# Where the delta rule's inverse gets its turned base: from TensorE's turn, or from the symmetric key product on VectorE

## The chip, the cores and the metric

One Trainium2 chip, of which the kernel uses one core. The time is that of one execution on the device, in microseconds (us). Before: 3284.41 us, the median of 3 runs (3278.21 to 3286.32). One execution was also recorded by the hardware profiler, and all rows come from it. PE is TensorE (PEld its weight loads), DVE is VectorE, ACT is ScalarE, POOL is GpSimd, SP is SyncE.

## The reference, cut to what matters

The program computes a block of two attention layers and then a second block (a gated delta rule beside latent attention, and a mixture of experts), all in float32. The change lies in the gated delta rule, which runs over 8 heads, forwards and backwards, first over 256 context rows and then over 512 token rows, in chunks of 64 rows. For one chunk of one head:

```
m     = where(strict, (k * beta) @ k.T * decay, 0)     # row i is scaled by beta[i]
t_inv = inverse of (I + m), lower triangular
u     = t_inv @ (v * beta)
w     = t_inv @ (k * beta * exp(g))
qk    = where(incl, q @ k.T * decay, 0)
then, chunk after chunk, with the state S:
v_new = u - w @ S
o     = (q * exp(g)) @ S + qk @ v_new
S     = S * chunk_decay + (k * exp(g_last - g)).T @ v_new
```

## The kernel before, in words

`delta_net` (L2506) runs in two parts. The setup (L2510 to L2614) makes the gates: the decays' logarithms `g`, `beta`, their sums `cum` and exponentials, with four small products on TensorE (L2604, L2606), and turns the values into rows.

The second part is `chain(hg)` (L2647), once for heads 0 to 3 (head group 0) and once for heads 4 to 7 (group 1). Each chain has a program for each of four engines (`run_tensor`, `run_gpsimd`, `run_scalar`, `run_vector`), written with `yield`; `in_turn` takes the two groups' programs of an engine step by step, group 0 first, so that the order of the work on each engine is fixed by where the yields stand. Between the engines there are only semaphores. Both programs run over 12 batches: 6 tiles of 128 rows (two chunks, one in each half of the partitions) forwards, then 6 backwards; tiles 0 and 1 are context (`t < TC`) and give no output.

A batch of a group goes so:
- TensorE sums the decays over the rows (L2691, into bank 1), multiplies keys by keys and for token tiles also queries by keys (L2699 or L2702, into bank 2, queries in its lower half), and turns the keys (L2705).
- VectorE subtracts `cum` and the mask of the decays (L2819, L2820), after which ScalarE takes the exponential (L2791) and copies the turned keys (L2795). VectorE then makes `m_all`, the key products by `beta` (L2822), and from it the base of the inverse, identity minus level 1 (L2825, L2826), and `qk_turned` (L2829).
- TensorE turns the base by 8 small products (L2713, 16 instructions in a group), and VectorE copies the turned base out of bank 0 (L2832).
- POOL waits until `m_all` of both groups stands, and then makes the five level masks (L2774) and, between them, the scaled rows (L2776, L2779, L2781).
- Five levels follow (block sizes 2 to 32). In each, TensorE makes the level product (L2684, 16 instructions in a group), ScalarE copies it (L2805), TensorE makes two products of it into the lower halves of banks 2 and 1 (32 instructions), and VectorE takes them off the turned inverse (L2839) and off the inverse (L2843). The last level multiplies by the decays (L2846).
- Then come `u` and `w` (L2733), and for each of the two chunks the state's products (L2745 to L2757) and VectorE's update of the state (L2860) and, for token tiles, of the output (L2867 to L2871).

`step(dve, ...)` is an instruction followed by a wait for its own end on the same engine. The tiles lie in rooms that are named in the profile by the buffer they are in: group 0's mostly in `v_channels`, group 1's in `weight_ring`; `banks` is PSUM.

Of the kernel before, what the change touches and what calls it, by code (L numbers as in the profile page):

```python
# [13 lines left out]
P = 128  # L14
# [1222 lines left out]
def second_constant_parts():  # L1237
    i = np.arange(P)
    row, col = i[:, None], i[None, :]
    same = (row // CHUNK) == (col // CHUNK)  # L1240
    parts = {}

    for d, before in (("f", col < row), ("b", col > row)):
        incl = same & (before | (row == col))
        parts["tri_" + d] = (incl.T) * 1.0
        parts["tri_half_" + d] = own_half((incl.T) * 1.0)
        parts["decay_t_" + d] = own_half(np.where(incl.T, 0.0, -NEG))
    parts["same"] = same * 1.0
    parts["half0"] = (row < CHUNK) * np.ones((1, P))
    parts["half1"] = (row >= CHUNK) * np.ones((1, P))  # L1250
    parts["ident_half"] = own_half(np.eye(P))
    s = 1
    while s < CHUNK:
        pair = (row // (2 * s)) == (col // (2 * s))
        level = (pair & (row % (2 * s) >= s) & (col % (2 * s) < s)) * 1.0
        parts[f"level_f{s}"] = own_half(level)
        parts[f"level_b{s}"] = own_half(level.T)
        s *= 2
    return spread(parts)
# [1246 lines left out]
def delta_net(kit, qk, v_tok, v_groups, small, s_park, al, dt, scratch, o):  # L2506
# [8 lines left out]
    with ExitStack() as st:  # L2515
# [9 lines left out]
        beg = sb("beta_exp_cum", [P, 2, TA, H])  # L2525
        chunk_decay = sb("chunk_decay", [P, 2, 2, TA, H])
        asked = kit.counter("softplus_asked", 3)
        given = kit.counter("softplus_given", 3)
        summed = kit.counter("cum_summed", 1)
        W = 2 * TA * H  # L2530
# [30 lines left out]
        def vector(dve):  # L2561
# [13 lines left out]
            step(dve, nc.vector.tensor_tensor(flat(egl), kit.ps[:, 1, 0:W], flat(cum), ALU.subtract))  # L2575
            dve.sem_inc(asked.sem, 1)
# [5 lines left out]
        def scalar(act):  # L2582
            astep = kit.act_step
            for r in range(2):
                astep(act, nc.scalar.activation(beta[:, r, :, :], ab[:, :, 16 + 8 * r:24 + 8 * r], ACT.Sigmoid))
# [13 lines left out]
        def tensor(pe):  # L2599
# [3 lines left out]
            for r, d in enumerate("fb"):  # L2603
                nc.tensor.matmul(kit.ps[:, 0, r * TA * H:(r + 1) * TA * H], kit.part("tri_" + d), g[:, r, :, :].rearrange("p t h -> p (t h)"), start=True, stop=True)  # L2604
            for b, name in ((1, "same"), (2, "half0"), (3, "half1")):
# [8 lines left out]
        halved = ("cum_rows", "decay", "m_all", "m_even", "m_odd", "t_inv", "t_inv_turned", "z_level", "qk_turned")  # L2614
# [31 lines left out]
        def chain(hg):  # L2646
# [6 lines left out]
            k_turned, trig_ready, cum_ready, prods, shifted, exps, m_ready, t_turned, t_ready = (  # L2653
                sig(n) for n in ("k_turned", "trig_ready", "cum_rows_ready", "kk_ready", "shifted", "decays_ready", "m_ready", "t_turned", "t_ready"))
# [25 lines left out]
            def run_tensor(pe):  # L2680
# [6 lines left out]
                for b, (r, t, new) in enumerate(batches):  # L2687
# [22 lines left out]
                    pe.wait_ge(t_ready.sem, t_ready(b + 1))  # L2710
                    for h in range(4):
                        for o in HALVES:
                            ins = nc.tensor.matmul(lower(0)[o, h, :], T["t_inv"][o, h, :], kit.part("ident_half")[o, :], start=True, stop=True, tile_position=(o.start, o.start))  # L2713
                    ins.then_inc(t_turned.sem, 1)
                    yield
                    for i, s in enumerate(LEVELS):
# [6 lines left out]
                        if i:  # L2723
                            pe.wait_ge(t_inv_next.sem, t_inv_next(4 * b + i))
                        quadrants(lower(2), T["t_inv"], T["z_level"]).then_inc(dt_sum.sem, 1)
# [36 lines left out]
            def run_gpsimd(pool):  # L2762
                for b, (r, t, new) in enumerate(batches):
# [3 lines left out]
                    nc.gpsimd.tensor_tensor(T["cum_rows"], mask4("tri_half_" + d), bc(g, r, t, CHUNK), ALU.mult).then_inc(trig_ready.sem, 1)  # L2767
                    yield
# [18 lines left out]
            def run_scalar(act):  # L2787
                for b, (r, t, new) in enumerate(batches):
                    yield
                    act.wait_ge(shifted.sem, shifted(b + 1))  # L2790
                    nc.scalar.activation(T["decay"], T["decay"], ACT.Exp).then_inc(exps.sem, 1)  # L2791
# [3 lines left out]
                    nc.scalar.activation(T["k_rows"], bank(0), ACT.Copy).then_inc(k_ready.sem, 1)  # L2795
                    yield
# [17 lines left out]
            def run_vector(dve):  # L2814
                for b, (r, t, new) in enumerate(batches):
                    d = "fb"[r]
                    yield
                    dve.wait_ge(cum_ready.sem, cum_ready(b + 1))
                    step(dve, nc.vector.tensor_tensor(T["decay"], lower(1), bc(cum, r, t, CHUNK), ALU.subtract))  # L2819
                    nc.vector.tensor_tensor(T["decay"], T["decay"], mask4("decay_t_" + d), ALU.subtract).then_inc(shifted.sem, 1)  # L2820
                    dve.wait_ge(prods.sem, prods(b + 1))
                    ins = nc.vector.tensor_tensor(T["m_all"], upper(2) if t >= TC else lower(2), bc(beta, r, t, CHUNK), ALU.mult)  # L2822
                    ins.then_inc(m_ready.sem, 1)
                    dve.wait_ge(m_ready.sem, m_ready(b + 1))
                    step(dve, nc.vector.tensor_tensor(T["t_inv"], T["m_all"], mask4(f"level_{d}1"), ALU.mult))  # L2825
# [7 lines left out]
                    yield  # L2833
                    tt = T["t_inv_turned"]
# [1009 lines left out]
```

## Time and profile before

| | |
|---|---|
| median of the runs | 3284.41 us |
| profiled execution, its span | 3284.9 us |
| TensorE busy over the span | 91% |
| VectorE, ScalarE, POOL | 38%, 20%, 8% |
| the chains of the delta rule | 1457 to 1950 us |
| granted clock over the span | 0.957 |

The span is that of one profiled execution from its first to its last instruction; the page gives no other time for that execution. Engine shares are means over stages with different limits; the delta rule's chains are about 15% of the span. The granted clock is 1.00 at 2.4 GHz and 0.50 at 1.2 GHz.

### The profile page before, as it was taken

The page shows a single profiled execution, that of the slowest core. Times are in us where ns is not written, and L with a number is a line of the kernel's source. Part 1 is how long each engine was busy: PE and PEld are TensorE (multiplying, and loading weights), DVE is VectorE, ACT ScalarE, POOL GpSimd, SP SyncE. Part 2 cuts the span into 40 slices and gives each one's busy share as a digit, 9 for nine tenths or more (in the row PEclk, how much of TensorE's full clock was granted, in tenths as well). Part 3 has the DMA queues.
Part 4 walks back from the last instruction along what each step waited for, and adds up shares of the span by engine and source line. Part 5 has one row for each costly group of instructions (what it writes and reads, how often), then busy time and mean ns, then how long its engine had stood idle before and what let it go on. Part 6 is the DMA issues. An engine that isn't in the chain of part 4 may idle for free. (4 is left out here: it accounts for less than half of the span.)

```text
span 3284.9 us, 43635 instructions
## 1 busy us (share of the span) xinstructions
PE 2999.6 (91%) x18685; PEld 1772.0 (54%) x18685; DVE 1235.7 (38%) x2364; ACT 648.4 (20%) x1444; POOL 250.2 (8%) x347
## 2 busy tenths in 40 slices
PE   6999998999898899999999979799999799999998
PEld 3434663456675555568888864366444444444443
DVE  1052451384443399425555546643001401111111
ACT  2111331011332355122112111532000100000000
POOL 0000110000010000013333310100000000000000
PEclk9999998998879899999999989899999799999999
DMA  7431013240001411000000021301321279999998
GB/s 259 153 133 46 1 52 97 89 78 27 1 1 65 152 52 51 12 29 3 2 2 2 2 88 69 115 1 68 146 76 51 88 322 427 427 427 426 427 427 361
DMA packets 130593, 431.68 MB, mean 131 GB/s; under 512 B 28978, under 2 KB 40502, under 8 KB 102621
## 3 DMA queue, kind: packets, MB, share of 16 engines
q1 hardware_dynamic: 130402, 428.89, 33.7%
q8 instruction: 149, 2.44, 0.3%
q14 instruction: 42, 0.34, 0.0%
HBM read 418.21 MB, written 10.66 MB: 131 GB/s over the span
## 5 line engine op out<-in xcount | busy, mean ns | idle before, releaser
L333 PE MATMUL banks<-weight_ring,rows_turned 128*128 128x512 f32 (+1 forms) x1576 | 679.7, 592 | 34.5 <-DMA weight_ring<-in_w_in 16.6
L333 PEld LDWEIGHTS banks<-weight_ring,rows_turned 128*128 128x128 f32 x1576 | 300.2, 196 | 406.7 <-issue 391.5
L2411 PE MATMUL banks<-rows_turned,weight_ring 128*128 128x256 f32 (+1 forms) x768 | 253.5, 490 | 1.8 <-PEq L1364 1.5
L2411 PEld LDWEIGHTS banks<-rows_turned,weight_ring 128*128 128x128 f32 x768 | 147.6, 192 | 101.0 <-issue 85.9
L3664 PE MATMUL banks<-weight_ring,chosen_turned 128*64 128x512 f32 (+1 forms) x696 | 174.3, 558 | 10.0 <-DMA weight_ring<-in_w_up 6.5
L3664 PE MATMUL banks<-expert_weights_early,chosen_turned 128*64 128x512 f32 (+1 forms) x672 | 169.3, 558 | 11.0 <-DMA expert_weights_early<-in_w_up 7.4
L1432 PE MATMUL banks<-weight_ring,mix_turned 128*128 128x512 f32 x320 | 138.8, 594 | 3.9 <-DMA weight_ring<-in_l_w_out 2.2
L3766 DVE TENSOR_TENSOR hidden<-hidden,banks 128x512 f32<-128x512 f32 (+1 forms) x24 | 14.0, 638 | 324.4 <-PE banks L3664 324.4
L2684 PE MATMUL banks<-v_channels 64*64 64x64 f32 (+1 forms) x2880 | 120.6, 231 | 0.7
L2684 PE MATMUL banks<-weight_ring 64*64 64x64 f32 (+1 forms) x2880 | 115.7, 226 | 0.4
L3664 PEld LDWEIGHTS banks<-weight_ring,chosen_turned 128*64 128x64 f32 x696 | 62.5, 137 | 97.4 <-issue 93.8
L333 PE MATMUL banks<-weight_ring,branch_turned 128*128 128x512 f32 x256 | 112.8, 594 | 1.9 <-PE banks L333 1.1
L3664 PEld LDWEIGHTS banks<-expert_weights_early,chosen_turned 128*64 128x64 f32 x672 | 60.8, 137 | 94.6 <-issue 90.9
L2684 PEld LDWEIGHTS banks<-v_channels 64*64 64x64 f32 x2880 | 105.2, 142 | 8.3 <-ACT v_channels L2805 5.7
L1432 PEld LDWEIGHTS banks<-weight_ring,mix_turned 128*128 128x128 f32 x320 | 60.3, 190 | 80.2 <-issue 77.6
L2684 PEld LDWEIGHTS banks<-weight_ring 64*64 64x64 f32 x2880 | 102.2, 138 | 1.7 <-issue 0.8
L3701 PE MATMUL banks<-expert_weights_early,hidden_turned 128*64 128x512 f32 x320 | 88.3, 596 | 10.6 <-issue 10.4
L3701 PE MATMUL banks<-weight_ring,hidden_turned 128*64 128x512 f32 x308 | 86.7, 595 | 10.4 <-issue 10.4
L2951 DVE TENSOR_TENSOR branch_gates<-branch_gates,banks 128x512 f32<-128x512 f32 x16 | 11.0, 687 | 217.1 <-PE banks L333 217.1
L1994 DVE SCALAR_TENSOR_TENSOR conv_output<-conv_input,conv_w_turned,conv_output 128x512 f32<-128x512 f32 x120 | 82.2, 747 | 1.0
L3769 DVE TENSOR_TENSOR expert_out<-banks,modulation_rows 128x512 f32<-128x512 f32 x16 | 10.3, 686 | 187.0 <-PE banks L3701 187.0
L2483 DVE RECIPROCAL conv_room<-conv_room 128x770 f32<-128x770 f32 x16 | 79.3, 4958 | 0.0
(550 smaller groups left out, 4378.3 us busy)
## 6 DMA issues: line engine op xcount, KB each, us to landing
weight_ring<-in_w_gate SPq DMA_DIRECT2D x29, 1408.0 KB, 17.6
weight_ring<-in_w_up SPq DMA_DIRECT2D x29, 1408.0 KB, 15.1
expert_weights_early<-in_w_gate SPq DMA_DIRECT2D x28, 1408.0 KB, 18.9
expert_weights_early<-in_w_up SPq DMA_DIRECT2D x28, 1408.0 KB, 15.6
expert_weights_early<-in_w_down SPq DMA_DIRECT2D x36, 1024.0 KB, 17.3
weight_ring<-in_w_down SPq DMA_DIRECT2D x35, 1024.0 KB, 17.4
weight_ring<-in_l_w_in SPq DMA_DIRECT2D x15, 2048.0 KB, 8.5
weight_ring<-in_w_in SPq DMA_DIRECT2D x13, 2048.0 KB, 7.8
```

The costliest lines, as they stand in the source:

```text
L333: ins = kit.nc.tensor.matmul(self.bank(u), lhsT, rhs, start=(k == 0), stop=(k == nk - 1))
L1432: ins = nc.tensor.matmul(kit.ps[:, u % R, 0:nn], mixT[:, k0 + j, t * P:(t + 1) * P], w[:, j, :], start=(c == 0 and j == 0), stop=(done == ...
L1994: ins = nc.vector.scalar_tensor_tensor(conv_y[:, f, :], src, cwT[:, f, tap:tap + 1], conv_y[:, f, :], ALU.mult, ALU.add)
L2411: ins = nc.tensor.matmul(kit.ps[:, bank(u), 0:n], w[:, k, f * P:(f + 1) * P], hT[:, k, h0:h0 + n], start=(k == 0), stop=(k == KD - 1))
L2483: step(dve, nc.vector.reciprocal(s, s))
L2684: ins = nc.tensor.matmul(out[o, h, :], lhsT[o, h, :], rhs[o, h, :], start=True, stop=True, tile_position=(o.start, o.start))
L2951: ins = nc.vector.tensor_tensor(dst, dst, psum, ALU.mult)
L3664: ins = nc.tensor.matmul(kit.ps[64 * s:64 * s + 64, 3 * mat + i, 0:nn], xe[:, p % 2, k0 + j, s * CAP:(s + 1) * CAP], w[s][:, j, n0:n0 + nn ...
L3701: ins = nc.tensor.matmul(kit.ps[64 * s:64 * s + 64, 6 + b, :], hidT[:, f0 + j, 64 * s:64 * s + 64], w[s][:, j, b * 512:(b + 1) * 512], sta ...
L3766: nc.vector.tensor_tensor(h, h, kit.ps[:, 3 + i, 0:nn], ALU.mult).then_inc(hid_ready.sem, 1)
L3769: nc.vector.tensor_tensor(ye[:, p % 2, b * 512:(b + 1) * 512], kit.ps[:, 6 + b, :], rows[:, 1, b * 512:(b + 1) * 512], ALU.mult).then_inc( ...
```

## The change

The key product is symmetric, so the turned base (column i scaled by `beta[i]`) can be made from it directly, without turning: in level 1 each column i has one row beside the diagonal, its pair i xor 1, so on the row's partition the factor needed is the `beta` of the pair's row.

- Setup: a constant `swap_pairs`, a product of it with `beta` on TensorE, and `pair_beta` = minus that on VectorE.
- POOL makes `base_mask`, the turned level-1 mask by `pair_beta`, right after the sums' rows (L2767) of a batch.
- VectorE's work at a batch's head is in another order: `m_all`, then the turned base (the key product by `base_mask`, plus the identity), then the base, and only then the two subtractions of the decays. `qk_turned` comes one step later. Seven operations a group take the place of six, and the copy of the turned base is gone.
- ScalarE copies the turned keys first and takes the exponential of the decays after it.
- TensorE's products for the turn are gone. The first level's second product (into bank 2) waits for the base and for `qk_turned` to have been read.

```diff
@@ setup
+    parts["swap_pairs"] = (col == (row ^ 1)) * 1.0
+            step(dve, nc.vector.tensor_scalar(flat(pair_beta), kit.ps[:, 0, W:2 * W], -1.0, None, ALU.mult))
+            pe.wait_ge(betas.sem, betas(1))
+            nc.tensor.matmul(kit.ps[:, 0, W:2 * W], kit.part("swap_pairs"), flat(beta), start=True, stop=True)
@@ run_tensor
                     pe.wait_ge(k_ready.sem, k_ready(b + 1))
-                    pe.wait_ge(t_ready.sem, t_ready(b + 1))
-                    for h in range(4):
-                        for o in HALVES:
-                            ins = nc.tensor.matmul(lower(0)[o, h, :], T["t_inv"][o, h, :], kit.part("ident_half")[o, :], start=True, stop=True, tile_position=(o.start, o.start))
-                    ins.then_inc(t_turned.sem, 1)
...
                         if i:
                             pe.wait_ge(t_inv_next.sem, t_inv_next(4 * b + i))
+                        else:
+                            pe.wait_ge(t_ready.sem, t_ready(b + 1))
+                            pe.wait_ge(qk_taken.sem, qk_taken(b + 1))
@@ run_gpsimd
+                    if b:
+                        pool.wait_ge(t_next.sem, t_next(5 * b - 4))
+                    nc.gpsimd.tensor_tensor(T["base_mask"], mask4(f"level_{'bf'[r]}1"), bc(pair_beta, r, t, CHUNK), ALU.mult).then_inc(base_ready.sem, 1)
@@ run_scalar
-                    act.wait_ge(shifted.sem, shifted(b + 1))
-                    nc.scalar.activation(T["decay"], T["decay"], ACT.Exp).then_inc(exps.sem, 1)
                     act.wait_ge(k_turned.sem, k_turned(b + 1))
                     if b:
                         act.wait_ge(rows_ready.sem, rows_ready(b))
                     nc.scalar.activation(T["k_rows"], bank(0), ACT.Copy).then_inc(k_ready.sem, 1)
+                    act.wait_ge(shifted.sem, shifted(b + 1))
+                    nc.scalar.activation(T["decay"], T["decay"], ACT.Exp).then_inc(exps.sem, 1)
@@ run_vector
+                    tt = T["t_inv_turned"]
+                    keys = upper(2) if t >= TC else lower(2)
+                    dve.wait_ge(prods.sem, prods(b + 1))
+                    nc.vector.tensor_tensor(T["m_all"], keys, bc(beta, r, t, CHUNK), ALU.mult).then_inc(m_ready.sem, 1)
+                    dve.wait_ge(base_ready.sem, base_ready(b + 1))
+                    step(dve, nc.vector.tensor_tensor(tt, keys, T["base_mask"], ALU.mult))
+                    nc.vector.tensor_tensor(tt, tt, mask4("ident_half"), ALU.add).then_inc(t_next.sem, 1)
+                    dve.wait_ge(m_ready.sem, m_ready(b + 1))
+                    step(dve, nc.vector.tensor_tensor(T["t_inv"], T["m_all"], mask4(f"level_{d}1"), ALU.mult))
+                    nc.vector.scalar_tensor_tensor(T["t_inv"], T["t_inv"], -1.0, mask4("ident_half"), ALU.mult, ALU.add).then_inc(t_ready.sem, 1)
                     dve.wait_ge(cum_ready.sem, cum_ready(b + 1))
                     step(dve, nc.vector.tensor_tensor(T["decay"], lower(1), bc(cum, r, t, CHUNK), ALU.subtract))
                     nc.vector.tensor_tensor(T["decay"], T["decay"], mask4("decay_t_" + d), ALU.subtract).then_inc(shifted.sem, 1)
-                    dve.wait_ge(prods.sem, prods(b + 1))
-                    ins = nc.vector.tensor_tensor(T["m_all"], upper(2) if t >= TC else lower(2), bc(beta, r, t, CHUNK), ALU.mult)
-                    ins.then_inc(m_ready.sem, 1)
-                    dve.wait_ge(m_ready.sem, m_ready(b + 1))
-                    step(dve, nc.vector.tensor_tensor(T["t_inv"], T["m_all"], mask4(f"level_{d}1"), ALU.mult))
-                    nc.vector.scalar_tensor_tensor(T["t_inv"], T["t_inv"], -1.0, mask4("ident_half"), ALU.mult, ALU.add).then_inc(t_ready.sem, 1)
+                    yield
                     dve.wait_ge(exps.sem, exps(b + 1))
                     if t >= TC:
-                        nc.vector.tensor_tensor(T["qk_turned"], lower(2), T["decay"], ALU.mult)
+                        nc.vector.tensor_tensor(T["qk_turned"], lower(2), T["decay"], ALU.mult).then_inc(qk_taken.sem, 1)
+                    else:
+                        dve.sem_inc(qk_taken.sem, 1)
                     yield
-                    dve.wait_ge(t_turned.sem, t_turned(b + 1))
-                    nc.vector.tensor_copy(T["t_inv_turned"], lower(0)).then_inc(t_next.sem, 1)
```

## Rows read from the trace of the kernel before

**Rows 1.** Windows: us; PE, PEld, DVE, ACT, POOL busy (instructions); granted clock; DMA share; GB/s.
```profile
1457.00:1950.00 493.00, 453.57 (x8336) 407.71 (x8336) 281.16 (x724) 95.24 (x217) 172.42 (x216) 0.97 0.01 2
1572.60:1575.10 2.50, 0.68 (x16) 0.57 (x16) 2.40 (x7) 0.90 (x2) 0.70 (x1) 1.00 0.00 0
1575.10:1578.50 3.40, 2.78 (x52) 2.81 (x54) 1.56 (x4) 0.38 (x1) 3.40 (x6) 0.51 0.00 0
```
**Rows 2.** Timeline inside the levels: start, us, engine, line, out<-in, xcount, idle before.
```profile
1543.07 0.38 ACT L2805 ACTIVATE v_channels<-banks 128x256 f32<-128x256 f32 x1 [2.18 <-PE banks L2684]
1543.51 1.01 PEld L2684 LDWEIGHTS banks<-v_channels 64*64 64x64 f32 x32 [0.15 <-ACT v_channels L2805]
1544.24 0.42 DVE L2839 TENSOR_TENSOR v_channels<-v_channels,banks 128x256 f32<-128x256 f32 x1 [1.21 <-PE banks L2684]
1546.10 0.38 ACT L2805 ACTIVATE v_channels<-banks 128x256 f32<-128x256 f32 x1 [2.18 <-PE banks L2684]
```
**Rows 3.** Timeline of batch 3's head, a token tile after a token tile.
```profile
1570.67 0.41 DVE L2819 TENSOR_TENSOR v_channels<-banks,cum 128x256 f32<-128x256 f32 x1
1571.12 0.42 DVE L2820 TENSOR_TENSOR v_channels<-v_channels,constants 128x256 f32<-128x256 f32 x1
1571.46 0.41 DVE L2822 TENSOR_TENSOR v_channels<-banks,beta 128x256 f32<-128x256 f32 x1
1571.58 0.42 ACT L2791 ACTIVATE v_channels<-v_channels 128x256 f32<-128x256 f32 x1 [17.96 <-DVE v_channels L2820]
1571.90 0.58 ACT L2795 ACTIVATE v_channels<-banks 128x512 f32<-128x512 f32 x1
1573.05 0.41 DVE L2819 TENSOR_TENSOR weight_ring<-banks,cum 128x256 f32<-128x256 f32 x1
1573.84 0.41 DVE L2822 TENSOR_TENSOR weight_ring<-banks,beta 128x256 f32<-128x256 f32 x1
1574.40 0.90 POOL L2774 TENSOR_TENSOR v_channels<-v_channels,constants 128x256 f32<-128x256 f32 x1 [28.77 <-DVE weight_ring L2822]
1574.74 0.83 DVE L2826 SCALAR_TENSOR_TENSOR weight_ring<-weight_ring,constants 128x256 f32<-128x256 f32 x1
1576.12 0.72 POOL L2774 TENSOR_TENSOR v_channels<-v_channels,constants 128x256 f32<-128x256 f32 x1
1576.80 1.03 POOL L2776 TENSOR_TENSOR v_channels<-v,beta 128x512 f32<-128x512 f32 x1
1577.73 0.38 ACT L2805 ACTIVATE v_channels<-banks 128x256 f32<-128x256 f32 x1 [2.88 <-PE banks L2684]
1578.23 1.18 PEld L2684 LDWEIGHTS banks<-v_channels 64*64 64x64 f32 x32
1579.12 0.42 DVE L2839 TENSOR_TENSOR v_channels<-v_channels,banks 128x256 f32<-128x256 f32 x1 [1.82 <-PE banks L2684]
```
**Rows 4.** Timeline of batch 11's head, the last.
```profile
1904.40 0.41 DVE L2819 TENSOR_TENSOR v_channels<-banks,cum 128x256 f32<-128x256 f32 x1
1913.05 0.42 DVE L2839 TENSOR_TENSOR v_channels<-v_channels,banks 128x256 f32<-128x256 f32 x1 [2.16 <-PE banks L2684]
```
**Rows 5.** Timeline of batch 1's head, a context tile after a context tile.
```profile
1493.00 0.69 PE L2699 MATMUL banks<-qk 128*64 128x64 f32 x16
1493.27 0.42 DVE L2819 TENSOR_TENSOR v_channels<-banks,cum 128x256 f32<-128x256 f32 x1
1500.47 0.42 DVE L2839 TENSOR_TENSOR v_channels<-v_channels,banks 128x256 f32<-128x256 f32 x1 [1.33 <-PE banks L2684]
```
**Rows 6.** Timeline in latent attention, where POOL and VectorE meet.
```profile
2086.33 2.76 POOL L3347 TENSOR_TENSOR keys_values<-keys_values,mean_squares 128x1536 f32<-128x1536 f32 x1 [164.98 <-DVE mean_squares L3314]
2086.42 4.28 DVE L3324 TENSOR_TENSOR queries<-queries,mean_squares 128x1536 f32<-128x1536 f32 x1
2094.94 1.69 DVE L3324 TENSOR_TENSOR queries<-queries,mean_squares 128x1536 f32<-128x1536 f32 x1
```
**Rows 7.** Timeline of the setup's products.
```profile
1451.80 0.98 PEld L2606 LDWEIGHTS banks<-log_decay,constants 128*128 128x128 f32 x6
```

More of the change, by code:

```diff
@@ L2525, in delta_net @@
         beg = sb("beta_exp_cum", [P, 2, TA, H])
+        pair_beta = sb("minus_beta_of_pair", [P, 2, TA, H])
         chunk_decay = sb("chunk_decay", [P, 2, 2, TA, H])
@@ L2529, in delta_net @@
         summed = kit.counter("cum_summed", 1)
+        betas = kit.counter("betas_ready", 1)
         W = 2 * TA * H
@@ L2584, in scalar @@
             for r in range(2):
-                astep(act, nc.scalar.activation(beta[:, r, :, :], ab[:, :, 16 + 8 * r:24 + 8 * r], ACT.Sigmoid))
+                ins = nc.scalar.activation(beta[:, r, :, :], ab[:, :, 16 + 8 * r:24 + 8 * r], ACT.Sigmoid)
+                ins.then_inc(betas.sem, 1) if r else astep(act, ins)
             astep(act, nc.scalar.activation(al[:, :], al[:, :], ACT.Exp))
@@ L2613, in delta_net @@
         whole = ("k_rows", "v_beta", "k_beta", "k_rest", "u", "w_turned", "state", "v_new")
-        halved = ("cum_rows", "decay", "m_all", "m_even", "m_odd", "t_inv", "t_inv_turned", "z_level", "qk_turned")
+        halved = ("cum_rows", "decay", "m_all", "m_even", "m_odd", "t_inv", "t_inv_turned", "z_level", "qk_turned", "base_mask")
         bufs = []
@@ L2652, in chain @@
             sig = lambda n, c=1: kit.counter(f"{n}_{hg}", c * N)
-            k_turned, trig_ready, cum_ready, prods, shifted, exps, m_ready, t_turned, t_ready = (
-                sig(n) for n in ("k_turned", "trig_ready", "cum_rows_ready", "kk_ready", "shifted", "decays_ready", "m_ready", "t_turned", "t_ready"))
+            k_turned, trig_ready, cum_ready, prods, shifted, exps, m_ready, base_ready, t_ready, qk_taken = (
+                sig(n) for n in ("k_turned", "trig_ready", "cum_rows_ready", "kk_ready", "shifted", "decays_ready", "m_ready", "base_mask_ready", "t_ready", "qk_taken"))
             masked, z_sum, z_ready, dt_sum, t_next = (sig(n, 5) for n in ("level_masked", "z_summed", "z_ready", "d_turned_summed", "t_next"))
@@ L2820, in run_vector @@
                     nc.vector.tensor_tensor(T["decay"], T["decay"], mask4("decay_t_" + d), ALU.subtract).then_inc(shifted.sem, 1)
-                    dve.wait_ge(prods.sem, prods(b + 1))
-                    ins = nc.vector.tensor_tensor(T["m_all"], upper(2) if t >= TC else lower(2), bc(beta, r, t, CHUNK), ALU.mult)
-                    ins.then_inc(m_ready.sem, 1)
-                    dve.wait_ge(m_ready.sem, m_ready(b + 1))
-                    step(dve, nc.vector.tensor_tensor(T["t_inv"], T["m_all"], mask4(f"level_{d}1"), ALU.mult))
-                    nc.vector.scalar_tensor_tensor(T["t_inv"], T["t_inv"], -1.0, mask4("ident_half"), ALU.mult, ALU.add).then_inc(t_ready.sem, 1)
+                    yield
                     dve.wait_ge(exps.sem, exps(b + 1))
                     if t >= TC:
-                        nc.vector.tensor_tensor(T["qk_turned"], lower(2), T["decay"], ALU.mult)
+                        nc.vector.tensor_tensor(T["qk_turned"], lower(2), T["decay"], ALU.mult).then_inc(qk_taken.sem, 1)
+                    else:
+                        dve.sem_inc(qk_taken.sem, 1)
                     yield
-                    dve.wait_ge(t_turned.sem, t_turned(b + 1))
-                    nc.vector.tensor_copy(T["t_inv_turned"], lower(0)).then_inc(t_next.sem, 1)
-                    yield
-                    tt = T["t_inv_turned"]
                     for i in range(5):
```

## The prediction

> **What bounds the kernel now.** I read the windows first: the delta rule's chains fill 493 us of the span and TensorE is busy in 454 of them, at a granted clock of 0.97 [rows 1]. Then one batch in order of time. The stage is twelve batches (numbered 0 to 11), one after the other, some 41 us each. Inside the five levels TensorE sets the pace: ScalarE's copy of one head group is followed at once by that group's 32 small products, with 0.15 us of idle time between, and a level takes 3.03 us (1543.07 to 1546.10) [rows 2]. The change touches only the head of a batch, between the state update of the batch before and the first level, and there another chain decides. In batch 3 VectorE begins at 1570.67 and works without a pause through six operations for head group 0 (2.38 us, to 1573.05), then six for group 1; the level begins when ScalarE has copied the first level product (1577.73) and TensorE has begun the next products (1578.23); VectorE takes their sum at 1579.12 [rows 3]. I call the time from VectorE's first operation of a batch to that line 2839 its head: 8.45 us in batch 3 and 8.65 us in batch 11 [rows 3, 4], 8.55 taken for the seven batches (3 to 6, 9 to 11) before which VectorE writes outputs; 7.20 us in batch 1, where it writes none [rows 5], and nearly so in the other four (0, 2, 7, 8).
>
> **Order of the work after the change.** Gone from a head are 32 turning products and two VectorE copies. Added are, per group, one multiply of a PSUM product and one add on VectorE, and one multiply on POOL (at most the 0.72 us of a mask, made after the previous batch's masks, in the 28.77 us for which POOL then idles [rows 3]: hidden). VectorE's block is now seven operations: keys by beta, turned base multiply, identity add, base multiply, base scalar_tensor_tensor, decay subtract, decay subtract. Pitches are 0.34 us where the next operation is free and 0.45 where a step waits for the one before [rows 3]: 0.34+0.45+0.34+0.45+0.34+0.45+0.34 = 2.71 us for group 0. TensorE's first level product no longer waits for the turned base, but that is worth little, since what is queued behind matters: ScalarE runs in program order, and its copy of the first level's product stands behind the exponential of group 1's decays, which VectorE now makes last of all fourteen operations. Before, those decays were the second operation of group 1's block; now they are the seventh. That wait ends last.
>
> **Group 1's block, with POOL beside it.** POOL starts its masks 0.56 us after group 1's keys-by-beta begins (1573.84 to 1574.40), as now [rows 3]. There the two engines get in each other's way. The scalar_tensor_tensor on two SBUF tiles, begun at 1574.74 in POOL's first mask, takes 0.83 us and ends 0.27 after POOL's end at 1575.30; POOL's two masks go by a pace of 0.86 us and not 0.72, so each waits about 0.14 for a VectorE operation [rows 3]. A tensor_tensor on two SBUF tiles does the same elsewhere: 1.69 us alone, 4.28 when begun 0.09 into POOL's 2.76 [rows 6]. So I let each of the four operations with two SBUF inputs (identity add, base multiply, scalar_tensor_tensor, second decay subtract) wait for POOL's current instruction. From the block's start: the add asks at 0.79, POOL's mask runs 0.56 to 1.28, the add ends at 1.55; POOL's next mask ends at 2.14, the base multiply at 2.41; the third mask at 3.00, the scalar_tensor_tensor at 3.27; the first decay subtract reads PSUM and is free (3.20 to 3.61); POOL's 1.03 us product runs 3.14 to 4.17 [rows 3], and the second subtract ends at 4.44. Bounds for that end: 2.79 if nothing blocks (0.34+0.45+0.34+0.45+0.34+0.45+0.42), 4.44 if all four do. I take 4.44, since both kinds of operation are seen blocked.
>
> From the last subtract to the level: exponential 0.04 later, next ScalarE operation 0.32 on [rows 3], level products 0.44 after the copy's start, VectorE 0.73 after those [rows 2]: 1.53 us. A head is then 2.71 + 4.44 + 1.53 = 8.68 us.
>
> The Trainium skill (SBUF — State Buffer, section on SBUF's two separate sides) says that a VectorE instruction with two SBUF inputs and a POOL instruction that reads SBUF exclude each other for their whole length, whichever starts first. It speaks against moving the decays behind four such instructions; the trace agrees where it has them side by side (0.83 and 4.28 us above).
>
> **The sum.**
> - Seven heads behind an output: 8.68 against 8.55, +0.13 each, +0.9 us. The 0.33 us longer block and the blocking eat what the missing turn gives.
> - Five heads without output: VectorE used to start on the decays while the key products ran; now its first operation needs them. In batch 1 these start at 1493.00 and take 0.69, so it starts 0.05 after 1493.69, 0.47 after its present start [rows 5]. Head 0.47 + 8.68 = 9.15 against 7.20: +1.95, five times +9.7 us. Nothing hides it.
> - Setup: one more 128 x 128 product ahead of the last value turns on TensorE. Three such take 0.98 us of loading [rows 7]: +0.3 us. VectorE's extra product of 96 columns falls in its wait for those turns: 0 (0.25 if it did not). The second constants grow by 128 columns in one load among others ahead of the projection: 0.
> - TensorE's clock. After the 0.68 us of work in the 2.5 us up to 1575.1 the granted clock falls to about 0.5 for some 3.4 us [rows 1], level 1.2 GHz. Today half of that lies in front of the first sum. After the change TensorE has two short bursts (the level products, 16 matmuls each) in some 6 us: from the head's 1.9 to its 8.0. So I expect a fall in every one of the twelve batches and about half a slow stretch inside the levels, where TensorE is the pace: 3.4 / 2 x 0.5 = 0.85 us, times 12 = +10.2. Bounds: 0, if the slow stretch lies in the idle time, and some 1.9 each (23), if two follow each other.
>
> 0.9 + 9.7 + 0.3 + 10.2 = +21.1 us. The profiled span is 3284.9 us, 0.5 above the median of 3284.4, so 3306.0 in that execution and 3306 against the median. POOL's masks stay in time: its order is the same and TensorE asks for them later.
>
> **Rivals.**
> - The clock does not fall inside the levels (it falls in the idle time, or recovers): without the 10.2, 3295. For it: the five batches without output show no fall today. Against: their gap closes earlier, and all seven others fall. The Trainium skill (TensorE: Matmul & The Clock Gate, section "Why this matters for your kernels") ties the fall to one long idle gap between bursts, and by it gaps as short as these would not trip it, which is this rival's time; the trace shows a fall with gaps of 1 to 2 us around a short burst, so I go by the row.
> - Two slow stretches in a row behind each head: 11 + 23, 3318. For it: two short bursts with an idle stretch before and behind them, where there is one now.
> - Other side: the blocking stays with the one scalar_tensor_tensor, as now in this stage. Place: group 1's block on VectorE. It asks at 1.58, POOL's second mask ends near 2.0, it ends at 2.27, the decays at 3.07 and the head at 7.31: 7 x (7.31 - 8.55) + 5 x (0.47 + 7.31 - 7.20) + 0.3 = -8.7 + 2.9 + 0.3 = -5.5, 3279. With no blocking at all, 12 x (2.79 - 4.44) + 10.9 = -8.9, 3276. It decides as soon as group 1's decays end before 3.5 us of its block (12 x 0.91 = 10.9). For it: no tensor_tensor of this stage shows 0.83 today. Against: [rows 6].
> - The change does nothing measurable, because TensorE's missing 1.1 us per batch was never late: that is inside the first and third rivals and has no time of its own.
>
> **Chances.** Forecast 0.50, one clock rival 0.20 (3295), two slow stretches 0.12 (3318), other side 0.15 (3276 to 3284), a larger gain 0.03. A measurement of this kernel tells about 0.3% (10 us) from no change. Faster by more: 0.05 (the larger gain and the low end of the other side). Within 0.3%, 3274.5 to 3294.3: 0.20 (the rest of the other side, and the first rival where its parts come out small). Slower: 0.75. Range 3288 to 3320: it takes in the first rival and the double slow stretch and leaves the other side out.
>
> **What would show it.** Line 2825's successors on group 1 (identity add, base multiply, scalar_tensor_tensor, second subtract) at about 0.8 us each beside POOL, 0.42 on group 0; ScalarE idle before its first level copy, released by VectorE through the exponential; first line-2839 sum 8.7 us behind the batch's first VectorE operation; no turning products; a clock near 0.5 at the start of the levels in all twelve batches. If the four operations stand at 0.42, or if the first level copy starts within 6.5 us of VectorE's start, the forecast is wrong on the fast side; if every slow stretch ends before the level products, it is 10 us too high.

## The result, and the profile after

The changed kernel takes 3316.9 us (median of 4, 3311.5 to 3320.0) against 3281.9 for the kernel before on the same chip: ratio 1.0106, 95% interval 1.0094 to 1.0119, +35 us. The forecast was 3306 with a range to 3320. Its direction and the path of its waits came out; one term, TensorE's clock, was 2.5 times too small. In each of the last two experiments below one execution stands far outside the others (12230 and 6178 us, cause unknown); the ratios leave it out.

Batch 3's head in the changed kernel, which answers to [rows 3] (timeline; start, us, engine, line, out<-in, idle before and its releaser):

```profile
1576.09 0.41 DVE L2829 TENSOR_TENSOR v_channels<-banks,beta 128x256 f32<-128x256 f32 x1
1578.46 0.43 DVE L2838 TENSOR_TENSOR v_channels<-v_channels,constants 128x256 f32<-128x256 f32 x1
1578.80 0.42 DVE L2829 TENSOR_TENSOR weight_ring<-banks,beta 128x256 f32<-128x256 f32 x1
1579.37 0.72 POOL L2782 TENSOR_TENSOR v_channels<-v_channels,constants 128x256 f32<-128x256 f32 x1 [29.86 <-DVE weight_ring L2829]
1579.59 0.78 DVE L2832 TENSOR_TENSOR weight_ring<-weight_ring,constants 128x256 f32<-128x256 f32 x1
1580.05 0.90 POOL L2782 TENSOR_TENSOR weight_ring<-weight_ring,constants 128x256 f32<-128x256 f32 x1
1580.29 0.94 DVE L2834 TENSOR_TENSOR weight_ring<-weight_ring,constants 128x256 f32<-128x256 f32 x1
1580.37 1.12 PE L2691 MATMUL banks<-v_channels 64*64 64x64 f32 x16 [2.37 <-POOL v_channels L2782]
1581.27 0.83 DVE L2835 SCALAR_TENSOR_TENSOR weight_ring<-weight_ring,constants 128x256 f32<-128x256 f32 x1
1581.78 1.22 POOL L2784 TENSOR_TENSOR v_channels<-v,beta 128x512 f32<-128x512 f32 x1
1582.02 0.41 DVE L2837 TENSOR_TENSOR weight_ring<-banks,cum 128x256 f32<-128x256 f32 x1
1582.47 0.81 DVE L2838 TENSOR_TENSOR weight_ring<-weight_ring,constants 128x256 f32<-128x256 f32 x1
1583.31 0.42 ACT L2803 ACTIVATE weight_ring<-weight_ring 128x256 f32<-128x256 f32 x1 [3.49 <-DVE weight_ring L2838]
1583.64 0.37 ACT L2813 ACTIVATE v_channels<-banks 128x256 f32<-128x256 f32 x1
1584.05 1.65 PE L2691 MATMUL banks<-v_channels 64*64 64x64 f32 x26 [1.71 <-ACT v_channels L2813]
1585.22 0.42 DVE L2850 TENSOR_TENSOR v_channels<-v_channels,banks 128x256 f32<-128x256 f32 x1 [1.03 <-PE banks L2691]
```

Group 0's block lasts 2.71 us (1576.09 to 1578.80). Group 1's lasts 4.48 (1578.80 to 1583.28): beside POOL each operation with two inputs in SBUF (the on-chip memory that VectorE and POOL both read) takes about twice its time, and the decay subtract that reads PSUM (2837) keeps 0.41. ScalarE's exponential waits 3.49 us for the last of them, the level copy stands behind it, and the first level sum comes 9.13 us into the head, where it was 8.45.

The four stretched operations over all twelve batches, and above them group 0's identity add for comparison (one line's instructions: count, ns min/median/max, first and last start). Group 0's operations write v_channels, group 1's write weight_ring:

```profile
L2832 DVE TENSOR_TENSOR v_channels<-v_channels,constants x12: 424/425/427, 1452.2 to 1929.5; 128x256 f32<-128x256 f32 x12
L2832 DVE TENSOR_TENSOR weight_ring<-weight_ring,constants x12: 780/783/787, 1454.9 to 1932.2; 128x256 f32<-128x256 f32 x12
L2834 DVE TENSOR_TENSOR weight_ring<-weight_ring,constants x12: 941/946/947, 1455.6 to 1932.9; 128x256 f32<-128x256 f32 x12
L2835 DVE SCALAR_TENSOR_TENSOR weight_ring<-weight_ring,constants x12: 828/832/835, 1456.6 to 1933.9; 128x256 f32<-128x256 f32 x12
L2838 DVE TENSOR_TENSOR weight_ring<-weight_ring,constants x12: 808/810/811, 1457.8 to 1935.1; 128x256 f32<-128x256 f32 x12
```

The clock, in the windows of the changed kernel that answer to [rows 1] (us; busy us of PE, PEld, DVE, ACT, POOL with instructions; granted clock; DMA share; GB/s):

```profile
1450.00:1950.00 500.00, 435.98 (x7700) 392.63 (x7701) 291.50 (x713) 89.55 (x210) 190.51 (x239) 0.91 0.01 2
1576.10:1580.30 4.20, 1.83 (x21) 1.30 (x20) 4.06 (x12) 1.25 (x3) 0.94 (x2) 1.00 0.00 0
1580.40:1587.10 6.70, 4.99 (x89) 4.80 (x91) 4.58 (x9) 0.96 (x3) 6.70 (x8) 0.50 0.01 2
1587.20:1598.80 11.60, 11.46 (x362) 10.77 (x360) 6.08 (x16) 3.07 (x8) 8.05 (x12) 1.00 0.02 4
```

Behind 1.83 us of work in 4.20 the clock stands at half for 6.8 us (the window shows 6.70 of them), twice the stretch of before, and about 1.9 us of it lies behind the first level sum. The stage's mean is 0.91, was 0.97. Summed over the stage, 40.5 us at half clock lie in the levels, where the kernel before had 0.5, and 41.5 in the heads, where it had 26.8.

The stage by its parts. A head runs from VectorE's first operation to the first level sum, the levels from there to group 0's multiply of the last level, the rest to the next head. Sums over twelve batches, in us:

| | heads | levels | rests | stage |
|---|---|---|---|---|
| after against before | +11.9 (97.6 to 109.5) | +17.2 (151.5 to 168.8) | +4.5 | +33.6 |

The profiled spans differ by only 24.7 (3309.6 and 3284.9), because in that execution the part ahead of the stage was 7.1 us shorter (VectorE's first operation of the stage at 1451.36, was 1458.45) and the tail 1.8 shorter.

### The profile page after: what moved, and what is told of

It is laid out like the page before. It is cut to its first block and busy times, and to the rows that moved or that the text cites. A ratio compares the mean times of both kernels' runs of the same rounds, so it can differ in the third digit from the quotient of the medians.

```text
span 3309.6 us, 42932 instructions
## 1 busy us (share of the span) xinstructions
PE 2997.1 (91%) x18303; PEld 1770.9 (54%) x18303; DVE 1258.8 (38%) x2389; ACT 646.6 (20%) x1444; POOL 269.0 (8%) x371
## 5 line engine op out<-in xcount | busy, mean ns | idle before, releaser
L2691 PE MATMUL banks<-v_channels 64*64 64x64 f32 (+1 forms) x2880 | 129.8, 243 | 53.3 <-POOL v_channels L2782 26.5
L2691 PEld LDWEIGHTS banks<-v_channels 64*64 64x64 f32 x2880 | 113.2, 152 | 64.2 <-ACT v_channels L2813 34.4
L2691 PE MATMUL banks<-weight_ring 64*64 64x64 f32 (+1 forms) x2880 | 125.7, 239 | 0.0
L2691 PEld LDWEIGHTS banks<-weight_ring 64*64 64x64 f32 x2880 | 112.4, 151 | 1.8
L3712 PE MATMUL banks<-weight_ring,hidden_turned 128*64 128x512 f32 x308 | 86.7, 596 | 11.4 <-issue 11.4
L3780 DVE TENSOR_TENSOR expert_out<-banks,modulation_rows 128x512 f32<-128x512 f32 x16 | 10.3, 686 | 186.4 <-PE banks L3712 186.4
## 6 DMA issues: line engine op xcount, KB each, us to landing
weight_ring<-in_w_gate SPq DMA_DIRECT2D x29, 1408.0 KB, 17.2
```

The source lines that it names most:

```text
L2691: ins = nc.tensor.matmul(out[o, h, :], lhsT[o, h, :], rhs[o, h, :], start=True, stop=True, tile_position=(o.start, o.start))
L3712: ins = nc.tensor.matmul(kit.ps[64 * s:64 * s + 64, 6 + b, :], hidT[:, f0 + j, 64 * s:64 * s + 64], w[s][:, j, b * 512:(b + 1) * 512], sta ...
```

## The experiments

In the diffs T["..."] are one head group's buffers; ratios are to the kernel before on the same chip.

**The two halves of the change apart.** First the directly made turned base, with the old order of VectorE and ScalarE:

```
 # base_only: the changed kernel with
+ VectorE: decay (2 subtracts), m_all, tt (multiply, add), t_inv (multiply, scalar_tensor_tensor)
- VectorE: m_all, tt (multiply, add), t_inv (multiply, scalar_tensor_tensor), decay (2 subtracts)
+ ScalarE: activation(decay, Exp), then activation(k_rows, bank(0), Copy)
- ScalarE: activation(k_rows, bank(0), Copy), then activation(decay, Exp)
```

> The turned base made directly, as in the changed kernel, but VectorE and ScalarE in the order of the kernel before: decays first, exponential first, the queries' product taken inside the block. Theory (the loss comes from the order: group 1's decays last, four VectorE operations behind POOL's masks in front of ScalarE's first level copy, and from the clock that this gap costs): first level copy 5.9 us after the head's start instead of 7.55, heads about 7.5 us in token batches and 7.2 to 7.7 in context batches, so 7 us less than before in the heads, and one slow stretch of the clock behind a head instead of two: 3270 to 3290 us. Rival (the direct base itself costs it, with one more VectorE operation per group and POOL's extra product): heads stay at 9 us and the time within 8 us of the changed kernel, 3309 or more.

Measured: 3287.8 us, ratio 1.0003 (0.9994 to 1.0013): no change. Heads take 6.9 to 7.9 us (sum 89.5, 8 less than before), levels 163.7, 12 more. The windows of batch 3, up to the fall and from it on:

```profile
1569.60:1576.60 7.00, 3.46 (x69) 2.87 (x70) 6.80 (x16) 2.45 (x6) 2.63 (x4) 1.00 0.00 0
1576.70:1579.90 3.20, 3.20 (x66) 3.20 (x64) 1.93 (x6) 0.02 (x1) 3.20 (x4) 0.50 0.02 5
1580.10:1590.90 10.80, 10.73 (x340) 10.07 (x336) 5.44 (x13) 3.08 (x8) 9.58 (x13) 1.00 0.02 5
```

In the 3.20 slow us TensorE is busy for all of them: the head is shorter, so the same slow stretch now falls on levels that TensorE paces (24.9 us at half clock in the levels over the stage), and takes the gain back.

Then the order alone, on the kernel before, with TensorE's turn kept:

```
 # order_only: the kernel before with
+ VectorE: m_all, t_inv (multiply, scalar_tensor_tensor), decay (2 subtracts)
- VectorE: decay (2 subtracts), m_all, t_inv (multiply, scalar_tensor_tensor)
+ ScalarE: activation(k_rows, bank(0), Copy), then activation(decay, Exp)
- ScalarE: activation(decay, Exp), then activation(k_rows, bank(0), Copy)
```

> The kernel before, with its turn on TensorE, but with the new order: base first, decays after it on VectorE, the exponential behind ScalarE's copy of the keys, the queries' product one step later. Theory (what ends last is the end of VectorE's blocks, wherever the base comes from): with five operations in a block instead of seven, group 1's second subtract ends at about 4.4 us of the head, the turned base is copied at 4.7, level products at 6.5: heads about 7.3 us in token batches and 0.5 more in context batches, whose first operation now waits for the key products; 3275 to 3290. Rival (the order alone makes the loss, as in the changed kernel): heads of 9 us, 3300 or more.

Measured: 3288.8 us, 1.0005 (0.9996 to 1.0015). Heads behind an output take 8.2 to 8.3 us (7.62 in batch 6), where 7.3 was expected: a miss. The level copy does start at 6.6 us, but the clock had fallen by then and its products ran slowly. Here is where that copy comes from in batch 3:

```profile
1576.69 0.83 DVE L2823 SCALAR_TENSOR_TENSOR weight_ring<-weight_ring,constants 128x256 f32<-128x256 f32 x1
1577.89 0.50 DVE L2826 TENSOR_TENSOR weight_ring<-weight_ring,constants 128x256 f32<-128x256 f32 x1
1578.42 0.42 ACT L2795 ACTIVATE weight_ring<-weight_ring 128x256 f32<-128x256 f32 x1 [1.62 <-DVE weight_ring L2826]
1579.19 1.12 PE L2684 MATMUL banks<-v_channels 64*64 64x64 f32 x16 [0.85 <-DVE v_channels L2832]
1580.35 0.38 ACT L2805 ACTIVATE v_channels<-banks 128x256 f32<-128x256 f32 x1 [1.52 <-PE banks L2684]
1582.06 0.42 DVE L2839 TENSOR_TENSOR v_channels<-v_channels,banks 128x256 f32<-128x256 f32 x1 [2.35 <-PE banks L2684]
```

The exponential is done at 1578.84, 1.5 us before the level copy, which is released by TensorE. Two of group 1's operations wait for POOL (0.83 and 0.50 us), not four, and that is not enough to make the decays last. So neither half costs anything measurable beside the kernel before, and both together cost 1.06%. The change is an interaction: of these kernels, only in the one with both the new order and the two added VectorE operations do the decays end last.

**Is it POOL that stretches the block?** POOL's masks were held until both groups' decays stand:

```
                     pool.wait_ge(m_ready.sem, m_ready(b + 1))
+                    pool.wait_ge(shifted.sem, shifted(b + 1))
```

> The changed kernel, with POOL's masks held back until both groups' decays are subtracted, so that no POOL instruction runs beside VectorE's blocks. Theory (POOL blocks the operations with two SBUF inputs): all four take 0.42 us in group 1 as in group 0, its block ends at 2.8 us instead of 4.5, but the first mask and with it the first level product come 1.5 us later; head about 8.4 us against 9.13, and the masks of the fourth level may come late: 5 to 8 us under the changed kernel, 3308 to 3312. Rival (the 0.8 us have another cause, group 1's buffers for one): the four operations stay at 0.8, and the time rises by the masks' delay, 1 us a batch.

Measured: 3312.8 us, 1.0077 (1.0062 to 1.0092). The base multiply over all batches, and batch 3:

```profile
L2835 DVE TENSOR_TENSOR weight_ring<-weight_ring,constants x12: 415/418/420, 1462.1 to 1932.9; 128x256 f32<-128x256 f32 x12
```
```profile
1581.50 0.42 DVE L2830 TENSOR_TENSOR weight_ring<-banks,beta 128x256 f32<-128x256 f32 x1
1583.87 0.42 DVE L2839 TENSOR_TENSOR weight_ring<-weight_ring,constants 128x256 f32<-128x256 f32 x1
1584.46 0.72 POOL L2783 TENSOR_TENSOR v_channels<-v_channels,constants 128x256 f32<-128x256 f32 x1 [30.06 <-DVE weight_ring L2839]
1585.44 1.12 PE L2691 MATMUL banks<-v_channels 64*64 64x64 f32 x16 [4.75 <-POOL v_channels L2783]
1586.60 0.38 ACT L2814 ACTIVATE v_channels<-banks 128x256 f32<-128x256 f32 x1 [1.86 <-PE banks L2691]
```

That settles the stretching: 0.946 us became 0.418, and the block 2.79 (1581.50 to 1584.29), the forecast's unblocked bound. But the wait has only moved: the level product now waits for the mask, starts at the slow clock, and the head grew to 9.15 to 9.53 us (sum 113.3) where 8.4 was expected. Levels fell to 158.7, since less of the slow time lies in them (15.2 us, was 40.5).

**Is the rest the clock?** Unused 128 x 512 products were put on TensorE in the head's gaps, behind group 1's turned keys and between the level products and their first sum:

```
+ if hg: n1 x nc.tensor.matmul(kit.ps[:, 4 * hg + 3, :], kit.part("same"), qk[:, 8, 2:514])   # behind k_turned
+ if i == 0 and hg == 0: n2 x the same                                                        # ahead of z_ready
```

> The changed kernel, with eight extra TensorE products per batch (128x128 by 128x512, about 0.43 us each, into a bank that is free there): four behind the turned keys of group 1, four before the second product of the first level; what they compute is not used. Theory (slow stretches of the clock inside the levels make about 23 of the 35 us): granted clock 1.00 through the heads, levels at 12.6 us instead of 14.1, head at 8.7; 3290 to 3297. Rival (the clock is a by-product, the wait is all): levels stay above 13.5 us or the extra products push the level products back; 3315 or more.

Measured with four and four: 3319.9 us, 1.0101 (1.0086 to 1.0116). The clock stood at 1.00 throughout the stage and the levels at 12.58 us each, but heads were 10.3 to 11.4: one such product takes 0.87 us, twice what I had put, so the four of the second place hold TensorE for 3.70:

```profile
1587.52 3.70 PE L2729 MATMUL banks<-qk,constants 128*128 128x512 f32 x8
```

Two and two:

> The changed kernel with half of the extra TensorE products (two behind the turned keys of group 1, two before the second product of the first level, 0.87 us each, as the run before showed; their result is not used), so that they end inside the idle time. Theory (heads of 9.1 us by the wait, of which 0.4 by the clock, and the rest of the loss in levels and state part by the clock): heads 8.7 us, levels 12.6, clock 1.00 in both; 6 to 9 us over before, 3291 to 3296. Rival (extra products cost about what the clock gives): 3310 or more.

Measured: 3289.7 us against 3280.6, 1.0028 (1.0017 to 1.0039). Windows of batch 3's head and levels, and the copy and sum in its timeline (the head begins at 1568.99):

```profile
1569.00:1577.70 8.70, 7.55 (x86) 4.50 (x87) 7.75 (x18) 2.21 (x6) 5.44 (x6) 1.00 0.01 2
1577.70:1590.20 12.50, 12.44 (x398) 11.77 (x394) 7.11 (x17) 3.07 (x8) 10.44 (x15) 1.00 0.01 4
```
```profile
1576.21 0.42 ACT L2809 ACTIVATE weight_ring<-weight_ring 128x256 f32<-128x256 f32 x1 [3.49 <-DVE weight_ring L2844]
1576.53 0.37 ACT L2819 ACTIVATE v_channels<-banks 128x256 f32<-128x256 f32 x1
1577.68 0.42 DVE L2856 TENSOR_TENSOR v_channels<-v_channels,banks 128x256 f32<-128x256 f32 x1 [0.60 <-PE banks L2691]
```

This is the change with its clock term removed. Every head is 8.69 to 8.71 us. VectorE and POOL run as in the changed kernel (group 1's four operations again take 0.78, 0.94, 0.83 and 0.81 us, and ScalarE again waits 3.49 for them), so what the extra products take away is the slow clock: from 1.0106 to 1.0028, 0.78% or 25.6 us. What is left, +9.1 us, is not yet the price of the longer wait alone, because the kernel before that it is measured against has slow stretches of its own (warm_before, below).

**The same products where the decays are early.** Three behind group 1's turned keys in base_only, and two in the kernel before ahead of group 1's turn:

> The kernel with the direct base in the old order, with three extra TensorE products per batch behind the turned keys of group 1 (0.87 us each, in its idle time of 3.4 us; result not used). Theory (its heads are 8 us shorter than before, and slow stretches at the start of the levels give that back): heads 7.3 us, levels 12.6 instead of 13.6; 10 to 13 us under before, 3272 to 3276. Rival (the head gain is lost for another reason): within 3 us of before.

> The kernel before, with two such extra products ahead of group 1's turn (idle time 2.1 us there). Theory: the seven slow stretches of the stage go, which cost only about 0.6 us each, since they cover the head and hardly the levels: token heads 7.9 to 8.1, levels 12.58; 3 to 6 us under before. It is the measure for how much of the next kernel's gain is the clock's. Rival (each slow stretch of 3.4 us costs 1.7 us): 12 us under before.

Measured: 3275.8 us, 0.9982 (0.9973 to 0.9990), and 3275.2 us, 0.9982 (0.9973 to 0.9991). Both beat the kernel before. Of heads and levels together, base_only went from 253.2 to 241.8 us and the kernel before from 249.1 to 244.3; between the two kernels, with the clock full, 2.5 us stay for the directly made base, which the medians don't resolve.

Now the two causes can be told apart on one footing. With the clock full in both, the change costs 14.5 us (3289.7 of warm_after_short against 3275.2 of warm_before, same chip; the parts give 14.1), by its longer heads and later starts. That leaves some 20 of the 35 us for the clock: the changed kernel loses 25.6 us to it and the kernel before 5.4.

**An earlier level product.** POOL's first mask was issued per group as soon as that group's m_all stands, in base_only, with three products ahead of group 1's level product:

```
-                    pool.wait_ge(m_ready.sem, m_ready(b + 1))
                     yield
+                    pool.wait_ge(m_ready.sem, m_ready(b + 1))
```

> Direct base, old order, and POOL makes group 0's first mask as soon as group 0's keys-by-beta stand, not when both groups' do; three extra TensorE products stand between the two groups' first level products. Theory: group 0's level product goes 2 us into the head, group 1's at about 5.5, second product at 6.1: heads 6.8 us, 15 us less than before in all heads and levels at 12.6; 3266 to 3272. Rival (POOL's early mask blocks group 0's operations and with them all that follows): heads 7.3 or more, no better than the kernel without it.

Measured: 3313.8 us, 1.0097 (1.0083 to 1.0110). A miss (3266 to 3272 was expected), and the trace shows why. The mask of group 0 ends at 1575.94, but its level product starts at 1579.18, released by ScalarE's copy of the other group's rows:

```profile
1575.21 0.73 POOL L2785 TENSOR_TENSOR v_channels<-v_channels,constants 128x256 f32<-128x256 f32 x1 [26.99 <-DVE v_channels L2835]
1579.18 0.68 PE L2691 MATMUL banks<-v_channels 64*64 64x64 f32 x16 [3.34 <-ACT weight_ring L2806]
1579.79 4.54 PE L2722 MATMUL banks<-qk,constants 128*128 128x512 f32 x6
```

TensorE's program has both groups' waits for k_ready ahead of both level products, and a wait in an in-order queue holds all behind it. The extra products came only then, and the three took 4.54 us of a falling clock. So that wait was moved behind group 0's level product, without and with two extra products:

```
-                    pe.wait_ge(k_ready.sem, k_ready(b + 1))     # ahead of the levels
+                        if i == 0: pe.wait_ge(k_ready.sem, k_ready(b + 1))
                         pe.wait_ge(masked.sem, masked(n + 1))
```

> Direct base, old order, POOL makes group 0's first mask as soon as group 0's keys-by-beta stand, and TensorE waits for the copy of group 1's keys only behind group 0's first level product (in the kernel before this one it waited for it ahead of both, at 5.2 us of the head, which is why the early mask gave nothing and the extra products came late). No extra products. Theory: group 0's level product at 2.2 us, group 1's at 5.4, second product at 6.0: heads 6.7 us instead of 7.4 with the direct base alone, 16 us less than before in all; and since TensorE's idle time is broken up, the clock may or may not fall: 3267 to 3280. Rival (what holds the head is group 1's base at the end of VectorE's blocks): heads 7.3 us or more, 3275 to 3285.

> The same with two extra TensorE products (1.74 us, result not used) between the first level products of the two groups, where TensorE would idle for 2.5 us. Theory: clock 1.00 in all heads and levels; heads 6.7 us, levels 12.6 to 12.8; 3264 to 3270, the fastest of all. Rival (as for the kernel without them): heads 7.3 us, 3273 to 3277, no better than the direct base in the old order with extra products.

Measured: 3288.0 us, 1.0004 (0.9994 to 1.0014), and 3281.0 us, 0.9980 (0.9972 to 0.9989). The first level copy starts 5.05 us into the head, a microsecond earlier than in base_only, but a head behind an output takes 7.94 us, not less than its 7.4 (6.7 was expected in both kernels: two more misses). What ends last is VectorE's block for group 1 (early_both_warm, head from 1569.18):

```profile
1575.36 1.22 POOL L2788 TENSOR_TENSOR v_channels<-v,beta 128x512 f32<-128x512 f32 x1
1575.71 1.15 DVE L2842 SCALAR_TENSOR_TENSOR weight_ring<-weight_ring,constants 128x256 f32<-128x256 f32 x1
1577.12 0.40 DVE L2854 TENSOR_TENSOR v_channels<-v_channels,banks 128x256 f32<-128x256 f32 x1
```

TensorE has the sum's product ready; VectorE sits in a scalar_tensor_tensor that waits for POOL's product of v and beta. That product can be made at any time:

```
-                        if i == 1: nc.gpsimd.tensor_tensor(T["v_beta"], v_tok.., bc(beta, r, t, P), ALU.mult)
+                    if b: pool.wait_ge(uw_sum.sem, uw_sum(b))   # behind base_mask, ahead of the head
+                    nc.gpsimd.tensor_tensor(T["v_beta"], v_tok.., bc(beta, r, t, P), ALU.mult)
```

> Direct base in the old order with three extra TensorE products, and POOL's scaled values (1.03 us per group) made in its idle time before a batch's head, not between its masks. Theory (levels of 12.8 us come from masks that POOL delivers late, heads of 7.4 are set by the second group's level product): levels 12.58, heads as they were, 2 to 3 us under the kernel without this: 0.9972 to 0.9978 of before. Rival (12.8 us has another cause): no change, 0.998.

> The kernel with both early starts and two extra TensorE products, with the same move of POOL's scaled values. Theory (its head of 7.9 us ends with group 1's scalar_tensor_tensor, which waited 1.15 us behind that 1.22 us POOL product): it now waits for a 0.72 us mask at most, 0.83 us, and the head is 7.6 us: 0.997 of before. Rival (the block's end is not what holds the head): heads 7.9, 0.998.

Measured: 3276.0 us, **0.9969 (0.9959 to 0.9978)**, and 3278.4 us, 0.9976 (0.9967 to 0.9985). The first is the best kernel of the study. Its last step over base_only_warm is 0.0013, with intervals that overlap; in the traces heads and levels sum to 240.3 us against 241.8. The levels came out as expected, 12.58 to 12.60 us instead of 12.8 in most batches: POOL's masks are in time. But batch 0's head grew from 7.27 to 8.17 us. The earlier level copy brought nothing there either: heads of 7.62 against 7.39. In the best kernel too the level copy is done in time (1579.14 to 1579.52) and the sum at 1580.44 comes when VectorE is through with group 1, whose scalar_tensor_tensor waited for a mask:

```profile
1579.14 0.38 ACT L2820 ACTIVATE v_channels<-banks 128x256 f32<-128x256 f32 x1 [1.24 <-PE banks L2691]
1579.35 0.83 DVE L2845 SCALAR_TENSOR_TENSOR weight_ring<-weight_ring,constants 128x256 f32<-128x256 f32 x1
1580.44 0.41 DVE L2857 TENSOR_TENSOR v_channels<-v_channels,banks 128x256 f32<-128x256 f32 x1
```

## Why the prediction was right, and where its size was off

- **Group 1's block, 4.44 us.** Right: 4.48 in batch 3. The four operations with two SBUF inputs take 0.78, 0.94, 0.83 and 0.81 us, the PSUM one 0.41, and without POOL beside them 0.42 (masks_wait). The Trainium skill (SBUF — State Buffer, section on SBUF's two separate sides) agrees with this in kind: the two engines take turns for whole instructions. The other side's rival (blocking stays with scalar_tensor_tensor) is refuted by the tensor_tensor rows.
- **What ends last.** Right: the exponential 0.03 us behind the last decay subtract, the level copy 0.33 behind that. The copy starts 7.55 us into the head, forecast about 7.5.
- **Head of 8.68 us, seven heads +0.9.** Right at the full clock: 8.69 in warm_after_short, and seven times 8.69 less the seven of before is +0.9. In the changed kernel itself the head is 9.13; the 0.44 on top is clock.
- **Five heads, +9.7.** Measured +8.9 at the full clock: the five heads sum to 43.5 us where they had 37.7, +5.8, and the heads' later starts are +3.1, in four batches (0.47, 1.25, 0.47 and 0.88; the first batch's start isn't resolved). The reference of 7.20 was from one batch; the five average 7.53, which is 1.7 us of overstatement.
- **Setup, +0.3.** Not resolved: the part ahead of the stage differs by up to 10 us between executions.
- These three together: forecast +10.9, measured +9.1 by medians (warm_after_short); the parts give 0.9 + 5.8 + 3.1, less 0.6 in the levels, +9.2.
- **Clock, +10.2.** This is the term that was mis-sized: 25.6 us by ratios (1.0106 to 1.0028); by parts 17.9 in the levels, 5.1 in the heads and 1.5 in the rests. The forecast had one fall in every batch, which is right, and took one stretch of 3.4 us with half of it in the levels, 0.85 us each. Measured are 1.49 us each in the levels, and 0.43 in each head, which the forecast put at nothing: it took the level products in the head at their full-clock times. Ten of the twelve batches show 6.8 us at 0.50 in one piece, one 10.2, one 3.4. They begin 3.1 to 8.2 us into the head; in batch 3 the clock falls at 1580.4, as the level products begin, behind 2.37 us without work. This is the rival "two slow stretches in a row", which I gave 0.12 and sized at 23 us, 3318; it deserved more.
- Three readings behind that term were wrong. "Today half of that lies in front of the first sum": all of batch 3's stretch does (1575.10 to 1578.50, the sum at 1579.12), as do 26.8 of the stage's 27.3 us. The gaps around the short burst are not "1 to 2 us" but 0.36 and 2.10. And one of the five batches without output does show a fall in the kernel before: batch 0, from 1459.1, so there were eight falls and not seven. The two rows of the kernel before (timeline and window):

```profile
1575.72 1.12 PE L2713 MATMUL banks<-constants,weight_ring 64*64 64x64 f32 x16 [2.10 <-DVE weight_ring L2826]
1459.10:1462.50 3.40, 3.40 (x25) 2.63 (x25) 2.77 (x8) 1.43 (x3) 0.00 (x0) 0.50 0.00 0
```

- The total, +35 against a forecast of +21, is off by this term alone (15.4 us too small, the others together 1.8 too large). The result lies in the range only because its upper end was drawn to take in the double slow stretch.
- The Trainium skill (TensorE: Matmul & The Clock Gate, section "Why this matters for your kernels") ties a fall to one long idle gap between bursts. The changed kernel doesn't bear that out: no gap of TensorE in batch 3's head is over 2.4 us and the clock falls; two pairs of filler products remove the fall.
- **That missing work on TensorE is no gain** was right: base_only frees 32 products and two copies per batch and the time stays the same. The clock takes back part of it; with the clock full in both kernels the medians still show no gain (0.9982 each) and the parts 2.5 us.

Open: why base_only's and the kernel before's stretches are single and the changed kernel's mostly double. masks_wait, with the same TensorE work as the changed kernel, has eight single ones and four double, and early_both has both kinds too. The runs show which kernel goes with which, not the rule. Also open is whether the best kernel's step over base_only_warm is real.

## What to carry to other kernels

Before work is taken off TensorE ahead of a stage that it paces, look at the granted clock behind its short bursts: the freed time may be paid back at half speed inside the stage. Here a few unused products, short enough to be done before the next real one asks, were worth more (0.18%) than the edit. Count what stands in an in-order queue ahead of the instruction on the path: here the new order and two added VectorE operations together made a wait that had been harmless on ScalarE the last of all. And lay an engine's operations with two SBUF inputs where POOL is idle, or POOL's movable work where that engine is.

## What was not expected of the hardware

- An fp32 128 x 128 by 128 x 512 product shows as two matmul instructions and holds TensorE for 0.87 us at the full clock (its two instructions start 0.43 us apart; four products took 3.70).
- A slow stretch of the stage lasted 3.4 us in the kernel before, 6.8 in most batches of the changed one, once 10.2 (from 1716.9).
- VectorE's wait for POOL goes by the rest of POOL's instruction, not by its own size: an operation of 0.42 took 0.83 beside a 0.91 us mask and 1.15 beside a 1.22 us product. Both ended 0.28 us behind POOL's instruction.
